# Hybrid attention and mixture-of-experts layer: weights re-laid in 1 MB units, and the expert loop pipelined by one pair

### What does this kernel compute?

```python
h = h + concat([attn_out, conv_out]) @ w_o                  # w_o: 2048 x 2048
hn = rms_norm(h, g_ffn)
# top-1 group of 4, then top-2 of its 8 experts; combine: (256, 32), two entries of a row are not zero
out = zeros_like(hn)
for e in range(32):
    hid = silu(hn @ w1[e]) * (hn @ w3[e])                   # w1, w3: 2048 x 512 each
    out = out + combine[:, e:e+1] * (hid @ w2[e])           # w2: 512 x 2048
h = h + out
gate = sigmoid(rms_norm(h, g_ple) @ w_ple_gate)             # 2048 x 2048
h = h + gate * (p @ w_ple_proj)
```

### What was edited?

The host lays the weights out anew. `moe` holds, for each pair and each of its 24 units, 128 partitions with 2048 consecutive floats each, so a partition's part of a unit is one run of 8 KB; before, it was four runs of 2 KB. `wo` and `gate` are laid out in the same way (before: two runs of 4 KB for each partition). The order of the units and their contents in SBUF stay the same.

In the expert loop the work of a pair is reordered. `select` for pair i + 1 is done on VectorE ahead of the hidden product of pair i, the gather of pair i + 1 stands between the w3 products and the hidden transposes of pair i, and its evacuation follows the hidden product on VectorE. The transposes of `hid` go to banks 2 and 4 instead of 0 and 1, the scatter rotates through banks 2, 3, 0, 1, and the first w1 product waits for six of the eight additions of the pair before instead of all. ScalarE computes both `silu` before it evacuates the first transposed `hid`. The first pair's selection and gather stand ahead of the loop, and the last pair is written out behind it. The overflow pass (more than 64 tokens of an expert), which doesn't run on these inputs, is changed in the same way.

```diff
--- before.py
+++ after.py
@@ -51,7 +51,7 @@
 SLOTS = 64
 PAIRS = EXPERTS // 2
 PASSES = S // SLOTS
-CREDIT = 1
+CREDIT = 3
 PAIR_UNITS = 24
 LAGS = 3 * P
 SUB = 256
@@ -296,29 +296,18 @@
             eng.wait_ge(dense_in[i % DENSE_RING], 16 * (i // DENSE_RING + 1))
             return i % DENSE_RING
 
-        wo_v = a["w_o"][0].rearrange("(u k p) n -> u p k n", k=2, p=P)
-        gate_v = a["w_ple_gate"][0].rearrange("(u k p) n -> u p k n", k=2, p=P)
 
         def dense_source(name, k):
             for c, c0, n in CHUNKS:
                 if c == name:
                     return a["w_in"][0, k * P:(k + 1) * P, c0:c0 + n]
-            half = int(name[2])
-            return wo_v[k, :, :, half * 1024:half * 1024 + 1024]
-
-
-        w13 = {n: a[n][0].rearrange("e (u k p) f -> e u p k f", k=4, p=P) for n in ("w1", "w3")}
-        w2_v = a["w2"][0].rearrange("e (k p) n -> e p k n", p=P)
+            return a["wo"][int(name[2]), k].rearrange("p (k n) -> p k n", k=2)
+
 
         def moe_source(i, u):
-            if u < 16:
-                e, name, uu = u // 8, ("w1", "w3")[u // 4 % 2], u % 4
-                src = w13[name][bass.ds(2 * i + e, 1), uu] if not isinstance(i, int) else w13[name][2 * i + e:2 * i + e + 1, uu]
-            else:
-                c, e = (u - 16) // 2, u % 2
-                sl = bass.ds(2 * i + e, 1) if not isinstance(i, int) else slice(2 * i + e, 2 * i + e + 1)
-                src = w2_v[sl, :, :, c * 512:(c + 1) * 512]
-            return src.rearrange("e p k f -> (e p) k f")
+
+            pair = slice(i, i + 1) if isinstance(i, int) else bass.ds(i, 1)
+            return a["moe"][pair, u].rearrange("i p (k f) -> (i p) k f", k=4)
 
         def as_rows(slot, k):
             return ring[:, slot, :].rearrange("p (k f) -> p k f", k=k)
@@ -387,14 +376,13 @@
                     sp.wait_ge(main["unit"], CREDIT + PAIR_UNITS * PAIRS - RING + n + 1)
                 else:
                     sp.wait_ge(s_gate, n - RING + 1)
-                half, k = n // 8, n % 8
                 if n == 0:
 
                     with nc.sync.Fori(1, PASSES) as turn:
                         with nc.sync.If(count > SLOTS * turn):
                             sp.wait_ge(over["unit"], CREDIT + PAIR_UNITS * PAIRS * turn)
                             sp.sem_inc(s_passes, 1)
-                sp.dma_start(as_rows(slot, 2), gate_v[k, :, :, half * 1024:half * 1024 + 1024])\
+                sp.dma_start(as_rows(slot, 2), a["gate"][n // 8, n % 8].rearrange("p (k n) -> p k n", k=2))\
                   .then_inc(gate_in[slot], 16)
             out_v = out[0].rearrange("(t p) n -> t p n", p=P)
             for b in range(8):
@@ -581,8 +569,9 @@
                 for e in range(2):
                     act.wait_ge(s["unit"], CREDIT + PAIR_UNITS * i + 8 * e + 4)
                     nc.scalar.activation(silu[:, e, :], ps[:, 2 + 2 * e, 0:SUB], ACT.Silu).then_inc(s["silu"], 1)
+                for e in range(2):
                     act.wait_ge(s["hT"], 2 * i + e + 1)
-                    nc.scalar.activation(hidT[:, e, :, :], ps[:, e, 0:SUB].rearrange("p (j n) -> p j n", j=2), ACT.Copy)\
+                    nc.scalar.activation(hidT[:, e, :, :], ps[:, 2 + 2 * e, 0:SUB].rearrange("p (j n) -> p j n", j=2), ACT.Copy)\
                       .then_inc(s["hT_sb"], 1)
                 for c in range(4):
                     act.wait_ge(s["unit"], CREDIT + PAIR_UNITS * i + 16 + 2 * c + 2)
@@ -884,14 +873,13 @@
             nc.vector.tensor_copy(top[:, 0:1], top[:, 24:25]).then_inc(s_most, 1)
             dve.wait_ge(s_most, 1)
 
-            def experts(s, i, pair):
-
+            def select(s, i, pair):
 
                 dve.wait_ge(s["selT"], CREDIT + i)
 
                 def spread(x):
 
-                    ap = x[:, :, bass.ds(2 * pair, 2)]
+                    ap = x[:, :, slice(2 * pair, 2 * pair + 2) if isinstance(pair, int) else bass.ds(2 * pair, 2)]
                     return ap.unsqueeze(3).to_broadcast([P, T, 2, SLOTS])
                 wide = [P, T, 2, SLOTS]
                 sel4 = sel.rearrange("p t (e s) -> p t e s", e=2)
@@ -901,23 +889,35 @@
                 nc.vector.tensor_tensor(selw.rearrange("p t (e s) -> p t e s", e=2), sel4, spread(comb),
                                         ALU.mult).then_inc(s["sel"], 1)
 
+            def evac_gathered(s, i):
+
                 for m in range(4):
                     dve.wait_ge(s["gath"], 4 * i + m + 1)
                     gain = cols[:, R_FFN + 4 * m:R_FFN + 4 * m + 4].unsqueeze(2).to_broadcast([P, 4, P])
                     nc.vector.tensor_tensor(xg[:, 4 * m:4 * m + 4, :], ps[:, m % 2, :].rearrange("p (k s) -> p k s", k=4),
                                             gain, ALU.mult).then_inc(s["xg"], 1)
+
+            def experts(s, i, pair, last):
+
+                if not last:
+                    select(s, i + 1, pair + 1)
                 for e in range(2):
                     dve.wait_ge(s["silu"], 2 * i + e + 1)
                     dve.wait_ge(s["unit"], CREDIT + PAIR_UNITS * i + 8 * e + 8)
                     nc.vector.tensor_tensor(hid[:, e, :], ps[:, 3 + 2 * e, 0:SUB], silu[:, e, :], ALU.mult).then_inc(s["hid"], 1)
+                if not last:
+                    evac_gathered(s, i + 1)
                 for c in range(8):
                     t, c0 = c % 2, c // 2 * 512
                     dve.wait_ge(s["scat"], 8 * i + c + 1)
                     hb = h[:, t, c0:c0 + 512]
-                    nc.vector.tensor_tensor(hb, ps[:, c % 4, :], hb, ALU.add).then_inc(s["add"], 1)
-
-            with nc.vector.Fori(0, PAIRS) as i:
-                experts(main, i, i)
+                    nc.vector.tensor_tensor(hb, ps[:, (c + 2) % 4, :], hb, ALU.add).then_inc(s["add"], 1)
+
+            select(main, 0, 0)
+            evac_gathered(main, 0)
+            with nc.vector.Fori(0, PAIRS - 1) as i:
+                experts(main, i, i, False)
+            experts(main, PAIRS - 1, PAIRS - 1, True)
             count = nc.vector.value_load(most[0:1, 0:1], min_val=0, max_val=S)
             with nc.vector.Fori(1, PASSES) as turn:
                 with nc.vector.If(count > SLOTS * turn):
...
@@ -1206,15 +1210,10 @@
             pe.wait_ge(s_most, 1)
             pe.wait_ge(s_xn, T)
 
-            def experts(s, arrived, i):
-
-                def unit(u):
-                    slot = u % RING
-                    pe.wait_ge(arrived[slot], 16 * (2 * i + (u // RING + 1)))
-                    return as_rows(slot, 4)
-
-                def gather(m4):
-
+            def gather(s, i):
+
+                pe.wait_ge(s["sel"], 2 * i + 2)
+                for m4 in range(4):
                     if m4 >= 2:
                         pe.wait_ge(s["xg"], 4 * i + (m4 - 1))
                     for kk in range(4):
@@ -1224,6 +1223,13 @@
                                                  start=(t == 0), stop=(t == T - 1))
                     m.then_inc(s["gath"], 1)
 
+            def experts(s, arrived, i, last):
+
+                def unit(u):
+                    slot = u % RING
+                    pe.wait_ge(arrived[slot], 16 * (2 * i + (u // RING + 1)))
+                    return as_rows(slot, 4)
+
                 def scatter(c):
 
                     pe.wait_ge(s["y"], 4 * i + c + 1)
@@ -1231,24 +1237,19 @@
                         n = 2 * c + t
                         if n >= 4:
                             pe.wait_ge(s["add"], CREDIT + 8 * i + n - 3)
-                        nc.tensor.matmul(ps[:, n % 4, :], selwT[:, t * P:(t + 1) * P], y[:, c * 512:(c + 1) * 512],
+                        nc.tensor.matmul(ps[:, (n + 2) % 4, :], selwT[:, t * P:(t + 1) * P], y[:, c * 512:(c + 1) * 512],
                                          start=True, stop=True).then_inc(s["scat"], 1)
 
+                pe.wait_ge(s_ple_sb, 8)
                 pe.wait_ge(s["sel"], 2 * i + 2)
-                pe.wait_ge(s["add"], CREDIT + 8 * i)
-                gather(0)
-
+                for t in range(T):
+                    m = nc.tensor.transpose(ps[:, 6, t * P:(t + 1) * P], selw[:, t, :], ident[:])
+                m.then_inc(s["selT"], 1)
+                pe.wait_ge(s["add"], CREDIT + 8 * i - 2)
                 for e in range(2):
                     for w in range(2):
                         for uu in range(4):
                             if e == 0 and w == 0:
-                                if uu < 3:
-                                    gather(uu + 1)
-                                else:
-                                    pe.wait_ge(s_ple_sb, 8)
-                                    for t in range(T):
-                                        m = nc.tensor.transpose(ps[:, 6, t * P:(t + 1) * P], selw[:, t, :], ident[:])
-                                    m.then_inc(s["selT"], 1)
                                 pe.wait_ge(s["xg"], 4 * i + (uu + 1))
                             rows = unit(8 * e + 4 * w + uu)
                             for kk in range(4):
@@ -1259,13 +1260,17 @@
```

(48 more changed lines are left out.)

### What did one profiled run look like?

The page is one execution under the profiler, slowest core; times in us unless marked ns, Lnnn a source line. Parts: engine busy times, 40 slices in busy tenths (PEclk is TensorE's granted clock), DMA queues, the critical chain, the costliest instruction groups (busy, mean ns, idle before and its releaser), DMA issues.

```text
span 1667.5 us, 20696 instructions
## 1 busy us (share of the span) xinstructions
PE 1575.8 (95%) x8498; PEld 900.1 (54%) x8498; DVE 303.9 (18%) x582; ACT 191.9 (12%) x355; POOL 16.1 (1%) x29
## 2 busy tenths in 40 slices
PE   7999999999999999999999999898898998998898
PEld 3344688884446455455455465464464554553443
DVE  0006243107012102102102102112012011021011
ACT  1101122000022111101101101101001111010200
POOL 0001100000000000000000000000000000000000
PEclk9999999999999999999999999999999999999999
DMA  9724544564447999999999999999999999999700
GB/s 324 269 79 134 171 132 149 169 195 150 151 161 250 387 387 387 387 387 387 387 387 387 387 387 387 387 387 387 387 387 387 387 387 387 387 387 393 286 27 25
DMA packets 224606, 498.81 MB, mean 299 GB/s; under 512 B 8520, under 2 KB 8680, under 8 KB 222016
## 3 DMA queue, kind: packets, MB, share of 16 engines
q1 hardware_dynamic: 222688, 492.86, 81.7%
q0 software_dynamic: 976, 2.63, 0.8%
q10 hardware_dynamic: 912, 2.90, 0.5%
HBM read 494.68 MB, written 3.67 MB: 299 GB/s over the span
## 4 chain that ended last, share of the span: by engine, by line
PE 84%; DMA 11%; DVE 2%; issue 1%; SPq 1%; ACT 0%; DVEq 0%; ACTq 0%
PE ps L1257 21%; PE ps L1274 14%; PE ps L1101 10%; DMA ring<-in_w 8%; PE ps L1088 8%; PE ps L1223 7%; PE ps L1234 7%; PE ps L1141 7%; PE ps L1309 7%; DMA ring<-in_w_in 3%; PE ps L1011 1%; PE ps L964 1%; SPq L333 1%; DVE work L901 0%; DVE work L898 0%
## 5 line engine op out<-in xcount | busy, mean ns | idle before, releaser
L1257 PE MATMUL ps<-ring,xT 128*64 128x256 f32 x4096 | 456.1, 381 | 0.0
L1257 PEld LDWEIGHTS ps<-ring,xT 128*64 128x64 f32 x4096 | 288.3, 137 | 147.2 <-issue 2.7
L1274 PE MATMUL ps<-ring,work 128*64 128x512 f32 x1024 | 249.3, 634 | 20.1 <-DMA ring<-in_w 15.6
L1088 PE MATMUL ps<-ring,xT 128*128 128x512 f32 x384 | 171.6, 608 | 4.5 <-DMA ring<-in_w_in 3.5
L1274 PEld LDWEIGHTS ps<-ring,work 128*64 128x64 f32 x1024 | 80.3, 144 | 174.9 <-issue 174.9
L1101 PE MATMUL ps<-xT,ring 128*128 128x256 f32 x768 | 171.7, 379 | 0.0
L1101 PEld LDWEIGHTS ps<-xT,ring 128*128 128x128 f32 x768 | 143.1, 190 | 18.6
L1223 PE MATMUL ps<-work,xn 128*128 128x128 f32 x1024 | 126.9, 280 | 26.1 <-DVE work L901 26.1
L917 DVE TENSOR_TENSOR h<-ps,h 128x512 f32<-128x512 f32 x128 | 88.5, 691 | 317.6 <-PE ps L1234 317.6
L1223 PEld LDWEIGHTS ps<-work,xn 128*128 128x128 f32 x1024 | 118.0, 192 | 51.3 <-DVE h L917 38.5
L1088 PEld LDWEIGHTS ps<-ring,xT 128*128 128x128 f32 x384 | 74.3, 195 | 98.0 <-issue 93.7
(11 more groups left out here) (174 smaller groups left out, 505.0 us busy)
## 6 DMA issues: line engine op xcount, KB each, us to landing
ring<-in_w SPq DMA_DIRECT2D x384, 1024.0 KB, 14.2
ring<-in_w_in SPq DMA_DIRECT2D x32, 768.0 KB, 4.3
ring<-in_w_in SPq DMA_DIRECT2D x16, 1024.0 KB, 28.9
ring<-in_w_o SPq DMA_DIRECT2D x16, 1024.0 KB, 5.4
ring<-in_w_ple_gate SPq DMA_DIRECT2D x16, 1024.0 KB, 15.5
ring<-in_w_in SPq DMA_DIRECT2D x16, 512.0 KB, 3.9
xT<-in_xT SPq DMA_DIRECT2D x4, 512.0 KB, 9.5
h<-in_x SPq DMA_DIRECT2D x2, 1024.0 KB, 45.2
```

The source lines that it names most:

```text
L1088: m = nc.tensor.matmul(ps[:, b, :], xT[:, k, t * P:(t + 1) * P], w[:, n * 512:(n + 1) * 512], start=(k == 0), stop=(k == KT - 1))
L1257: m = nc.tensor.matmul(ps[SLOTS * half:SLOTS * (half + 1), 2 + 2 * e + w, 0:SUB], xg[:, k, SLOTS * e:SLOTS * (e + 1)], rows[:, kk, SUB * h ...
L1274: m = nc.tensor.matmul(ps[SLOTS * e:SLOTS * (e + 1), 4 + c, :], hidT[:, e, k % 2, SLOTS * (k // 2):SLOTS * (k // 2 + 1)], rows[e][:, k, :] ...
```

### How fast was the old version?

| | us |
|---|---|
| time, median of 3 runs | 1667.94 (1667.68 to 1669.71) |
| the profiled execution, its own time | 1669.3 |
| its span in the trace | 1667.5 |
| expert loop on TensorE: first gather to last scatter | 511.8 to 1540.3 |
| TensorE busy (matmul) over the span | 1575.8 (95%) |
| idle time of TensorE ahead of the gather matmuls, put down to the selection | 26.1, 15 times |
| idle time ahead of the w2 matmuls, put down to a DMA into the ring | 15.6, 12 times |

### Did it help?

The kernel now needs 5.0% less time.

| | before, us | after, us |
|---|---|---|
| time, median | 1667.81 | 1583.83 (1582.75 to 1586.93) |
| ratio, 95% interval | | 0.950 [0.948, 0.952] |
| first gather to last scatter on TensorE | 511.8 to 1540.3: 1028.5 | 511.4 to 1458.4: 947.0 |
| what follows the expert loop | 127.2 | 126.8 |

The spans of the two profiled executions, 1667.5 and 1585.2 us, differ by 82.3 us, and 81.5 us of that lie in the expert loop: what stands before and behind it takes as long as it did, within 0.4 us.

What follows compares the result with a forecast made beforehand. Two close limits bound the expert loop, DMA (65.0 us a pair) and TensorE (64.1 us). Sixteen pairs at about 61.0 us, 976 us, plus some 3 us make 979 instead of 1028.5 us: kernel 1619 us, range 1608 to 1636.

Steps and rivals of the forecast that it cites:

- both parts are needed: Expert loop: new layouts and pipelining are both required for the forecast 49.5 us less.
- The bandwidth, from the packet's cost: Expert-loop weight loads: 8 KB packets, extrapolated from 2 and 4 KB, give 412 to 424 GB/s, 59.4 to 61.1 us a pair.
- the slow rival: Expert loop: 8 KB runs stream at only 307 GB/s, a pair takes 82 us, kernel about 1950 us; chance of slower 0.04.
- TensorE's work in a pair: Expert loop: 64.1 us a pair less its idle time leaves 60.5 us of matmuls and transposes.
- the 1.30 us wait: Expert loop, TensorE waiting for the hidden product: leaves each pair because the gather stands between the projections.
- The wait for the selection: Expert loop, TensorE: 1.74 us leaves each pair because the selection is done a pair ahead.
- The DMA keeps up: Expert loop: with TensorE's period at about 61.0 us, weight loads at 59.4 to 61.1 us a pair keep pace.
- The other stages: Dense and gate stages: bound by TensorE, they stay as they are and their new layouts buy nothing.

### Why was the prediction wrong in size and right in direction?

**What made the kernel 84 us faster.** Two limits of the expert loop, the DMA engines and TensorE, lay within a few per cent of each other, and the change lowered both. A pair's weights (25.17 MB) kept the DMA engines busy for 65.0 us at 387 GB/s in runs of 2 KB, and 59.6 us at 422 GB/s in runs of 8 KB. TensorE's own pace for a pair went from 62.5 us, or 64.2 us when part of it ran at half clock, to 58.3 us. Either half alone does little: the new layouts with the old loop took 1652.6 us (0.992 of before), the new loop with the old layouts 1668.9 us (1.001, with 75 us of waits for weights where the other waits had been), and both together 1583.8 us (0.950). The prediction said that both parts are needed and forecast a faster kernel; that step was right.

**The bandwidth, from the packet's cost.** The prediction took the cost of a packet of 2 KB and of one of 4 KB from the trace, carried it on to 8 KB, and estimated 412 to 424 GB/s. The trace of after has 422 GB/s at full share from 540 us to the end of the loop. A window of the opening stretch with 307 GB/s at full share, from which the slow rival was priced, has 300 GB/s in the kernel after too, but nothing like it came up in the loop; what held it down was not measured. The Trainium skill, "DMA: Bandwidth & Descriptors", section "Bandwidth", has 425 GB/s for a 16 MB load by a core alone, issued from GpSimd, and a ceiling of 435 GB/s at the SBUF ports. The 422 GB/s here, issued from SyncE, lie just under both. The same section gives a core about 358 GB/s when both cores of an HBM domain stream. Here one core worked, at 387 and 422 GB/s; no run here has a second one streaming.

**The term that was mis-sized: TensorE's work in a pair.** The prediction took one early pair of 64.1 us, subtracted its idle time and called the rest, 60.5 us, work that nothing would change; with 0.5 us of waiting left that made 61.0 us a pair. This is the step that failed: the pace came out at 58.3 us, of which 57.5 us are work. There are two parts to the 2.7 us.

- The pair it was read from had its first two w2 units at half clock for a part: 8.78 us for 32 matmuls that take 7.09 us in the fifth pair of the same kernel. Five of its first eight pairs had such a stretch. The granted clock in it was 0.50, the lower of the two levels (1.2 GHz), right after TensorE had stood idle twice, 1.30 us between the transposes of the hidden product and 0.52 us ahead of the w2 products. A busy engine was read as work, and 1.7 us of it was a slow clock. That the fall needs the idle time, and costs this much, was shown by giving TensorE useless matmuls in the gap of 1.30 us, in the old loop with the new layouts: nothing needed came sooner, yet the loop went from 1013.0 to 997.7 us (kernel 1652.6 to 1634.4 us), and no slow stretch was left. After the change no pair has one. The idle time alone does not decide it: seven of 16 pairs of that old loop had the same gaps and kept the full clock. What decides between them stays open.
- The gather now runs in one piece: 7.25 us from its start to the next matmul, where the pieces between w1 units took 7.7 us, and the 256 matmuls of w1 and w3 take 27.8 us in one piece where they took 28.2 us. These are differences between the two timelines; no run has them by themselves. With smaller ones in the w2 stage, and less what the wait for ScalarE's evacuation grew by (0.52 to 0.82 us), that is the other 1 us.

**The right wait, the wrong cause.** The prediction put the end of the 1.30 us wait down to the place of the next pair's gather, between the projections. With the gather moved behind the hidden transposes the wait stayed away and the kernel took the same, 1584.3 us. What had caused it was ScalarE's order: it would not compute the second expert's silu before it had evacuated the first expert's transposes, and those stand behind all the w3 products on TensorE. The old loop with the new layouts and only this order changed took 1618.4 us, 34 us less than without it; about 18 us of that are the wait (1.14 us in each of 16 pairs) and 15 us the clock. The prediction gave this line of the diff no part and no price.

**The wait for the selection.** It was forecast at 1.74 us in each pair, and it went, 26 us in 15 pairs, by doing the selection a pair ahead. The step from the loop with ScalarE's order alone (979.5 us) to the whole new loop (947.0 us) holds it and the undivided gather together, less what the late pairs now wait for the DMA engines; the selection was not run by itself.

**"The DMA keeps up."** With TensorE at 61.0 us for a pair it would have: 59.6 us is less. At 58.3 us it does not: once the weights loaded ahead into the ring (12 slots of 1 MB) are used up, after eight pairs, a pair takes 59.6 us, and the loop ends some 14 us later than TensorE's pace would have it. The prediction's sum was 979 us for the loop, 16 pairs of 61.0 us and some 3 us for its start and end. Corrected, it is 979 us, less 16 x 2.7 = 43 us, less 3 us for a start and an end that cost nothing, plus 14 us given back to the DMA: 947 us, as measured.

**The other stages.** The prediction said that the new layouts of the output and gate weights buy nothing, since TensorE bounds those stages. The part behind the expert loop took 126.8 us against 127.2, and TensorE reached the loop at 511.4 us against 511.8.

### What carries over to other kernels?

When two limits lie close together, price the pace of each by itself before adding up waits: here a change to one alone was worth 0.8% or nothing, and what TensorE won alone it paid back as waits for weights. Read an engine's own work from several pairs of a loop, and look for the same group of matmuls with two durations: if it has two, look at the granted clock in the longer one. Here that was a slower clock and no work, and filling or removing the idle time ahead of it gave it back too. When a wait goes, find the engine whose order made it, on the timeline of all engines, before putting it down to the most visible move in the diff.

### What did the runs show of the hardware?

- Idle times of 1.30 us and 0.52 us, with a transpose of 0.44 us between them, stood ahead of a fall of TensorE's granted clock to its lower level in 9 of 16 pairs (new layouts, old loop), and 1.7 us were lost each time; in the other seven pairs the same idle times did not bring it. With 0.16 us and 0.52 us (ScalarE's order changed as well) it did not fall at any w2 start, nor with the 0.82 us of the full change. In the last pair, waits for weights ahead of w2 went either way: 1.99 us in the full change without a fall (3.65 us for 16 matmuls), 2.53 us with the gather moved behind the transposes with one (8.78 us for 32).
- Useless matmuls in an idle gap of 1.30 us made the kernel faster, 1652.6 to 1634.4 us (15.3 us of it in the loop), when they fit the gap; when they overran it by 0.94 us in each pair, the gain was used up (1655.0 us).
- A float32 matmul of the filler, with 128 columns, is two matmuls in the trace: 11 of them are 22 and took 2.62 us, 5 of them are 10 and took 1.28 us.
- Full DMA share meant 387 GB/s with packets of 2 KB, 411 with 4 KB and 422 with 8 KB. Divided among the 16 engines, that is 84.7, 159.5 and 310.6 ns for one packet. The 4 KB figure is from one window of 4 us, the others from the whole loop.
